# Wider token tiles in two sub-tiles for the ConvFFN of a two-layer decoder step on eight cores

## The chip, the cores and the metric

The kernel runs as one program on the eight cores of one Trainium2 chip. Each core works on its own tokens and its own copy of the weights' stream; there is no exchange between cores. The metric is the device time in microseconds (us) of the slowest core. A core has TensorE (PE, matmuls, with its weight loads shown apart as PEld), VectorE (DVE), ScalarE (ACT), GpSimd (POOL, used here only to issue DMAs that convert float32 weights to bfloat16 on the way) and SyncE (SP, other DMAs).

## The reference

Two layers; each is an attention and gMLP block and then a gated ConvFFN. The change is in the second part alone:

```python
def _layer(x, c, pos, attend, conv_prev, p):
    ...
    h = _rmsnorm(x, p['g_ffn']) * (1 + sc_f) + sh_f
    hu = h @ p['w_ffn_in']                       # 1024 -> 2*2816
    ext = jnp.concatenate([conv_prev.astype(hu.dtype), hu], axis=1)
    conv = p['conv_b'] + sum(p['conv_w'][j] * ext[:, j:j + t] for j in range(CONV_W))   # CONV_W = 3
    gate, up = jnp.split(conv, 2, axis=-1)
    x = x + g_f * ((jax.nn.silu(gate) * up) @ p['w_ffn_out'])
    return x, k, v, vg, ext[:, -(CONV_W - 1):]
```

It is applied to four prompts of 4096 tokens (half a prompt for each core, with 384 tokens ahead of it that are computed again) and to 128 sample sequences of 8 tokens (16 sequences, so 128 tokens, for each core), which have their own convolution cache.

## The kernel before

Features lie on the 128 partitions and tokens along the free dimension. The residual stream `XT` stays in SBUF; the weights do not fit beside it and are streamed.

**The FFN of a layer.** The prompt tokens (2304 in layer 0, 2176 in layer 1) are cut into tiles of 510: four full ones and a rest of 264 (layer 0) or 136 (layer 1). The 128 sample tokens go with the last tile. For each tile there are three steps:

- `ffn_norm` (through `norm_mod`): one ACT square of the tile, eight matmuls with ones for the sum, Ln and Exp on ACT, and eight pairs of a DVE scalar_tensor_tensor (called stt below) and an ACT Identity that write `hF1`. With the sample tokens it is done once more for them, with DVE alone in place of the pairs. The scratch of the square lies over `cgt`/`cut`, so it waits for the end of the pass 1 before it.
- `ffn_pass1`: a loop over 22 feature blocks f. One POOL DMA brings a block of w_ffn_in into one of six buffers `WG`; 16 matmuls of 512 columns (8 for the gate half, 8 for the up half) fill two PSUM banks; for each half ACT writes the scaled middle tap and two stt on DVE add the other two taps; then ACT's Silu and one DVE product into `actT`. The two pairs of banks and the buffers `cgt`, `cut` alternate with f. In the last tile each half also has 8 matmuls of 128 columns for the sample tokens, ACT copies (`cvp`, `ext`), an ACT Identity, a DVE copy, two stt of 128 columns and another DVE copy (`cvs`), and there is a second Silu and product.
- `ffn_pass2`: a loop over 8 output blocks m. One POOL DMA brings a block of w_ffn_out into one of three buffers `WD`; 22 matmuls over the tile's columns (with the 128 sample columns in the same matmul) into bank 4 or 5; one stt on DVE adds the result into `XT`, and two small DVE operations do so for the sample tokens.

The norm of tile i+1 stands between pass 1 and pass 2 of tile i. In layer 0 `mod1_piece` (one POOL DMA of w_ada, 8 tiny matmuls, one DVE operation of 17 columns) is called for every second f until 48 of them are done.

**What sets the order.** `Sched` reorders operations in the attention regions, but the FFN sets `S.reorder = False`: there every engine runs its operations as the code writes them, and one that waits holds all that stands behind it on that engine. The POOL queue is in order too: a DMA into a buffer waits until the matmuls that read it are done. Tokens such as "ps4" or "hF" stand for whole buffers, so a reader of `hF1` waits for the last writer of any part of it. Nearly all instructions are issued from one-line helpers: matmuls at L461, ACT at L469, DVE at L472 (tensor_tensor), L476 and L478 (tensor_scalar), L481 (stt) and L484 (copy), DMAs at L457. So groups of the profile are told apart by their shapes. All big buffers are carved from one tensor, `sb_OV`.

Of the kernel before, what the change touches and what calls it, by code (L numbers as in the profile page):

```python
# [8 lines left out]
BF16 = mybir.dt.bfloat16  # L9
# [6 lines left out]
NPT = NB * 128  # L16
# [300 lines left out]
def build_nc():  # L317
# [4 lines left out]
    with st:  # L322
# [105 lines left out]
        actT = cb.take([NF, 510], BF16)  # L428
        NWG, NWD = 6, 3
        WG = [cb.take([8, 256], BF16) for _ in range(NWG)]  # L430
        WD = [cb.take([NF, 128], BF16) for _ in range(NWD)]
        hF1 = cb.take([8, 640], BF16)
# [380 lines left out]
        def ffn_norm(l, ti, t0, W, first, samp_too):  # L813
            xtok = "XTf%d" % ti
            if first:
                memset(hF1[:, :, 0:2], 0.0, ["hF"])
            else:
                cp(hF1[:, :, 0:2], hsave[:, :, :], ["hsave"], ["hF"])
            norm_mod(l, xtok, t0, W, False, 24, hF1, 2, "hF", xsqF, CCT, lnF, rstdF, tmpF, PS[6], "ps6")
            if first:  # L820
                c0 = 2 + (384 - 2 - t0)
                ts(hF1[:, :, c0:c0 + 2], hF1[:, :, c0:c0 + 2], mcore[:, 0:1], None, ALU.mult, None, ["hF", "mcore"], ["hF"])
            cp(hsave[:, :, :], hF1[:, :, W:W + 2], ["hF"], ["hsave"])
            if samp_too:
                norm_mod(l, "XTs", SOFF, 128, True, 24, hF1, 512, "hF", xsqF, CCT, lnF, rstdF, tmpF, PS[6], "ps6")

        def ffn_pass1(l, ti, t0, W, last, samp_too):
            NW = W + 2
            ht = "hF"
            for f in range(NF):  # L830
                if l == 0 and f % 2 == 0:
                    mod1_piece()
# [5 lines left out]
                par = f % 2  # L838
                cg, cu = cgt[par], cut[par]
                for half, (psb, ct, dst) in enumerate(((PS[2 * par], "ps%d" % (2 * par), cg), (PS[2 * par + 1], "ps%d" % (2 * par + 1), cu))):  # L840
                    j = half * NF + f
                    for k in range(8):
                        mm(psb[:, 0:NW], WG[ws][:, k, half * 128:half * 128 + 128], hF1[:, k, 0:NW], k == 0, k == 7, [wt, ht], [ct])
                    dtok = "c%d_%d" % (half, par)
                    act(dst[:, 0:W], psb[:, 2:NW], AF.Identity, [ct, "small"], [dtok], bias=conv_bT[:, l, j:j + 1], scale=conv_wT[:, l, 2, j:j + 1])
                    stt(dst[:, 0:W], psb[:, 1:NW - 1], conv_wT[:, l, 1, j:j + 1], dst[:, 0:W], ALU.mult, ALU.add, [ct, dtok, "small"], [dtok])
                    stt(dst[:, 0:W], psb[:, 0:NW - 2], conv_wT[:, l, 0, j:j + 1], dst[:, 0:W], ALU.mult, ALU.add, [ct, dtok, "small"], [dtok])
                    if last:
                        act(cvp[:, j, :], psb[:, NW - 2:NW], AF.Copy, [ct], ["cvp"])
                    if samp_too:  # L850
                        ps2nd = PS[4 + half]
                        c2 = "ps%d" % (4 + half)
                        for k in range(8):
                            mm(ps2nd[:, 0:128], WG[ws][:, k, half * 128:half * 128 + 128], hF1[:, k, 512:640], k == 0, k == 7, [wt, ht], [c2])
                        ex = ext[half]
                        et = "ext%d" % half
                        act(ex[:, :, 2:10], ps2nd[:, 0:128].rearrange("p (s t) -> p s t", t=8), AF.Copy, [c2], [et])
                        cp(ex[:, :, 0:2], ccS[:, j, :].rearrange("p (s r) -> p s r", r=2), ["ccS"], [et])
                        d3 = dst[:, 512:640].rearrange("p (s t) -> p s t", t=8)
                        act(d3, ex[:, :, 2:10], AF.Identity, [et, "small"], [dtok], bias=conv_bT[:, l, j:j + 1], scale=conv_wT[:, l, 2, j:j + 1])  # L860
                        stt(d3, ex[:, :, 1:9], conv_wT[:, l, 1, j:j + 1], d3, ALU.mult, ALU.add, [et, dtok, "small"], [dtok])
                        stt(d3, ex[:, :, 0:8], conv_wT[:, l, 0, j:j + 1], d3, ALU.mult, ALU.add, [et, dtok, "small"], [dtok])
                        cp(cvs[:, j, :].rearrange("p (s r) -> p s r", r=2), ex[:, :, 8:10], [et], ["cvs"])
                act(cg[:, 0:W], cg[:, 0:W], AF.Silu, ["c0_%d" % par], ["c0_%d" % par])
                tt(actT[:, f, 0:W], cg[:, 0:W], cu[:, 0:W], ALU.mult, ["c0_%d" % par, "c1_%d" % par], ["actT%d" % f])
                if samp_too:
                    act(cg[:, 512:640], cg[:, 512:640], AF.Silu, ["c0_%d" % par], ["c0_%d" % par])
                    tt(actT[:, f, W:W + 128], cg[:, 512:640], cu[:, 512:640], ALU.mult, ["c0_%d" % par, "c1_%d" % par], ["actT%d" % f])

        def ffn_pass2(l, ti, t0, W, samp_too):  # L870
            xtok = "XTf%d" % ti
            WT = W + (128 if samp_too else 0)
            for m in range(8):
# [5 lines left out]
                yb = PS[4 + m % 2]  # L879
                yt = "ps%d" % (4 + m % 2)  # L880
                for f in range(NF):
# [226 lines left out]
```

## Time and profile before

| | us |
|---|---|
| median of two timed runs (2741.75 and 2756.66) | 2749.2 |
| the profiled execution, its own time | 2737.73 |
| its span on the slowest core (2), and on the quickest | 2736.2, 2713.8 |
| PE busy, DVE busy, ACT busy in that span | 1994.0 (73%), 1626.3 (59%), 1261.2 (46%) |
| FFN of layer 0, from its first square to its last update | 702.9 to 1463.1 |
| FFN of layer 1 | 1995.8 to 2711.5 |
| DMAs for w_ffn_in and w_ffn_out | 220 and 80 |

Times in the rows are us from the span's start, on core 2. Busy time of PE is modelled, as matmuls are pipelined; the clock column is the share of full TensorE speed that was granted (0.5 is 1.2 GHz, 1.0 is 2.4 GHz). The page's own division into 40 slices mixes stages here, so the FFN was cut into its stages by the starts of the squares.

### The profile page before, as it was taken

The numbers are of one execution on the slowest core, as the hardware profiler recorded it, in microseconds if no ns is written. First come the engines' busy times: TensorE is split into PE (matmuls) and PEld (weight loads), VectorE is DVE, ScalarE is ACT, GpSimd is POOL, SyncE is SP. The second block draws the span as 40 slices with busy tenths as digits, with TensorE's granted clock in tenths as the row PEclk, the third lists the DMA queues.
The fourth block names the chain that finished last, engine by engine and source line by source line (L and its number), as shares of the span: only waits on it lengthen the run. The fifth ranks groups of instructions, "written<-read, shape, count | busy, mean of one in ns | idle before, by whom it ended". The sixth has DMA issues, their size and how long they took to land.

```text
span 2736.2 us, 35958 instructions; the slowest of 8 cores (2713.8 to 2736.2 us)
## 1 busy us (share of the span) xinstructions
PE 1994.0 (73%) x12720; PEld 1105.6 (40%) x12720; DVE 1626.3 (59%) x3519; ACT 1261.2 (46%) x2552; POOL 197.5 (7%) x376
## 2 busy tenths in 40 slices
PE   0117777886789898978553778878678989898664
PEld 0114444454434343434331454545433434343553
DVE  0026766665685858584662666676567667675552
ACT  0026676663453535352431766666345344443440
POOL 0000000000112111111000000000010101111000
PEclk9999888796799999989886897888679999998656
DMA  8660000001679898988436100000175959595646
GB/s 188 139 129 9 5 9 5 5 8 33 120 135 154 142 158 139 158 139 146 75 66 129 38 5 5 9 5 6 33 125 101 169 101 169 101 170 91 119 86 195
DMA packets 67987, 247.20 MB, mean 90 GB/s; under 512 B 8672, under 2 KB 17376, under 8 KB 64736
## 3 DMA queue, kind: packets, MB, share of 16 engines
q0 software_dynamic: 53120, 213.61, 46.3%
q1 hardware_dynamic: 14688, 31.29, 3.4%
q8 instruction: 102, 1.67, 0.2%
q14 instruction: 77, 0.63, 0.1%
HBM read 446.70 MB, written 11.76 MB: 168 GB/s over the span
## 4 chain that ended last, share of the span: by engine, by line
PE 43%; DVE 18%; ACT 16%; DMA 15%; issue 6%; POOL 0%; DVEq 0%; ACTq 0%; SPq 0%; POOLq 0%
PE ps L461 43%; ACT sb_OV L469 15%; DVE sb_OV L481 8%; DMA sb_OV<-w_ffn_in 6%; DVE sb_OV L472 5%; DMA sb_XT<-xT 3%; DMA sb_OV<-w_in 3%; DMA sb_OV<-w_ffn_out 2%; DMA sb_OV<-w_ada 1%; ACT L469 1%; DVE sb_OV L484 1%; DVE sb_OV L478 1%; DVE sb_XT L481 1%; DVE sb_OV L490 1%; DVE sb_MOD L478 0%
## 5 line engine op out<-in xcount | busy, mean ns | idle before, releaser
L461 PE MATMUL ps<-sb_OV 128*128 128x512 bf16 (+10 forms) x10740 | 1854.3, 330 | 437.9 <-ACT sb_OV L469 232.6
L461 PEld LDWEIGHTS ps<-sb_OV 128*128 128x128 bf16 (+2 forms) x10740 | 992.7, 108 | 1237.1 <-ACT sb_OV L469 274.3
L481 DVE SCALAR_TENSOR_TENSOR sb_OV<-ps,sb_small,sb_OV 128x510 f32<-128x510 f32 (+4 forms) x1004 | 644.4, 654 | 154.8 <-ACT sb_OV L469 128.9
L469 ACT ACTIVATE sb_OV<-ps 128x256 bf16<-128x256 f32 (+7 forms) x898 | 320.6, 379 | 375.3 <-PE ps L461 264.3
L469 ACT ACTIVATE sb_OV<-ps,sb_small 128x510 f32<-128x510 f32 (+2 forms) x440 | 307.1, 716 | 386.9 <-PE ps L461 385.8
L469 ACT ACTIVATE sb_OV<-sb_OV 128x510 f32<-128x510 f32 (+6 forms) x759 | 319.9, 432 | 351.0 <-DVE sb_OV L481 239.6
L472 DVE TENSOR_TENSOR sb_OV<-sb_OV 128x510 bf16<-128x510 f32 (+8 forms) x664 | 333.9, 503 | 58.1 <-ACT sb_OV L469 25.3
L481 DVE SCALAR_TENSOR_TENSOR sb_XT<-ps,sb_MOD,sb_XT 128x256 f32<-128x256 f32 (+4 forms) x224 | 122.7, 548 | 324.6 <-PE ps L461 324.3
L461 PE MATMUL ps<-sb_OV,sb_ones 128*64 128x256 bf16 (+6 forms) x816 | 129.0, 307 | 107.0 <-ACT sb_OV L469 107.0
L481 DVE SCALAR_TENSOR_TENSOR sb_OV<-sb_XT,sb_MOD,sb_OV 128x256 f32<-128x256 f32 (+4 forms) x240 | 123.9, 536 | 99.6 <-ACT sb_OV L469 91.9
L472 DVE TENSOR_TENSOR sb_OV<-ps,sb_OV 128x256 bf16<-128x256 f32 (+4 forms) x235 | 107.1, 456 | 88.7 <-ACT sb_OV L469 58.7
L457 POOL DMA_DIRECT2D sb_OV<-w_ffn_in x220 | 117.3, 541 | 491.9 <-PE ps L461 435.7
L469 ACT ACTIVATE sb_OV<-sb_OV,sb_MOD 128x256 bf16<-128x256 f32 (+4 forms) x240 | 132.1, 550 | 37.3 <-DVE sb_OV L481 22.1
L469 ACT ACTIVATE sb_OV<-sb_XT 128x2048 bf16<-128x2048 f32 (+4 forms) x34 | 71.6, 2105 | 141.9 <-DVE sb_MOD L478 90.3
L461 PEld LDWEIGHTS ps<-sb_OV,sb_ones 128*64 128x64 bf16 (+1 forms) x816 | 76.2, 138 | 135.2 <-ACT sb_OV L469 113.0
L469 ACT ACT_TABLE_LOAD x91 | 116.8, 1283 | 8.6 <-DVE sb_OV L481 5.9
L461 PE MATMUL ps<-sb_scT,sb_OV 128*128 128x17 bf16 x384 | 10.9, 175 | 138.1 <-ACT sb_scT L469 101.1
L481 DVE SCALAR_TENSOR_TENSOR sb_OV<-sb_OV,sb_small 128x128 f32<-128x128 f32 x176 | 61.9, 352 | 53.6 <-ACT sb_OV L469 50.4
L457 POOL DMA_DIRECT2D sb_OV<-w_ffn_out x80 | 42.6, 538 | 568.5 <-PE ps L461 511.9
L472 DVE TENSOR_TENSOR sb_OV<-sb_OV,sb_msk 128x512 bf16<-128x512 bf16 (+1 forms) x152 | 60.2, 427 | 27.1 <-ACT sb_OV L469 17.1
L490 DVE TENSOR_REDUCE sb_OV<-sb_OV 128x4 f32<-128x512 f32 x74 | 50.5, 683 | 37.0 <-ACT sb_OV L469 36.3
L461 PEld LDWEIGHTS ps<-sb_scT,sb_OV 128*128 128x128 bf16 x384 | 10.6, 104 | 138.4 <-issue 102.0
(45 smaller groups left out, 469.5 us busy)
## 6 DMA issues: line engine op xcount, KB each, us to landing
sb_OV<-w_ffn_in POOLq DMA_DIRECT2D x220, 512.0 KB, 12.0
sb_OV<-w_ffn_out POOLq DMA_DIRECT2D x80, 704.0 KB, 8.5
sb_OV<-w_ada POOLq DMA_DIRECT2D x4, 3072.0 KB, 35.6
sb_WA<-w_ada POOLq DMA_DIRECT2D x48, 256.0 KB, 12.0
sb_XT<-xT SPq DMA_DIRECT2D x8, 1280.0 KB, 6.9
yT<-sb_XT SPq DMA_DIRECT2D x1, 8192.0 KB, 21.8
sb_OV<-w_in POOLq DMA_DIRECT2D x8, 960.0 KB, 8.3
sb_OV<-w_out POOLq DMA_DIRECT2D x2, 2048.0 KB, 19.4
```

The costliest lines, as they stand in the source:

```text
L457: S.op(eng, lambda e: e.dma_start(out=out, in_=in_), reads, writes, chan=chan, cost=(1.0 if eng == "pool" else 0.15), lat=2.0 + nbytes / 2 ...
L461: S.op("pe", lambda e: e.matmul(out, lhsT, rhs, start=start, stop=stop), reads, writes, cost=0.035 + fsz(rhs) * 0.0006)
L469: S.op("act", lambda e: e.activation(out, in_, func, **kw), reads, writes, cost=0.22 + fsz(out) * 0.00085)
L472: S.op(eng, lambda e: e.tensor_tensor(out, in0, in1, op), reads, writes, cost=0.2 + fsz(out) * 0.00105)
L478: S.op(eng, lambda e: e.tensor_scalar(out, in0, s1, s2, op0, op1), reads, writes, cost=0.2 + fsz(out) * 0.00105)
L481: S.op(eng, lambda e: e.scalar_tensor_tensor(out, in0, scalar, in1, op0, op1), reads, writes, cost=0.2 + fsz(out) * 0.00105)
L484: S.op(eng, lambda e: e.tensor_copy(out, in_), reads, writes, cost=0.2 + fsz(out) * 0.00105)
L490: S.op("dve", lambda e: e.reduce_sum(out, in_, AX.X), reads, writes, cost=0.2 + fsz(in_) * 0.00105)
```

## The change

The tile width becomes 768 tokens, as `WMAX`. A tile is two sub-tiles of 384 (in layer 1 the last tile has 640 tokens, two of 320). So layer 0 has three tiles (768 each) and layer 1 has three (768, 768, 640), against five each before. One block of w_ffn_in serves both sub-tiles, and so does one of w_ffn_out. There are 132 and 48 of these DMAs, against 220 and 80. To make room, `WG` has three buffers, not six, and `WD` two, not three. The norm is done for the two sub-tiles one after the other. In pass 1 everything is done once for each sub-tile; the sample tokens' part goes with the last sub-tile of the last tile. In pass 2 each sub-tile and the sample tokens have their own 22 matmuls and their own bank. `mod1_piece` is called for every f, still 48 times.

```diff
-        actT = cb.take([NF, 510], BF16)
-        NWG, NWD = 6, 3
+        WMAX = 768
+        HS = 2 + WMAX
+        actT = cb.take([NF, WMAX + 128], BF16)
+        NWG, NWD = 3, 2
...
-            norm_mod(l, xtok, t0, W, False, 24, hF1, 2, "hF", xsqF, CCT, lnF, rstdF, tmpF, PS[6], "ps6")
+            for (t0, W) in subs:
+                norm_mod(l, xtok, t0, W, False, 24, hF1, 2 + (t0 - T0), "hF", xsqF, CCT, lnF, rstdF, tmpF, PS[6], "ps6")
...
             for f in range(NF):
-                if l == 0 and f % 2 == 0:
+                if l == 0:
                     mod1_piece()
...
-                par = f % 2
-                cg, cu = cgt[par], cut[par]
+                for si, (t0, W) in enumerate(subs):
+                    off = t0 - T0
+                    NW = W + 2
+                    lastsub = (si == len(subs) - 1)
+                    par = p1ctr[0] % 2
+                    p1ctr[0] += 1
+                    cg, cu = cgt[par], cut[par]
...
-                        mm(psb[:, 0:NW], WG[ws][:, k, half * 128:half * 128 + 128], hF1[:, k, 0:NW], k == 0, k == 7, [wt, ht], [ct])
+                            mm(psb[:, 0:NW], WG[ws][:, k, half * 128:half * 128 + 128], hF1[:, k, off:off + NW], k == 0, k == 7, [wt, ht], [ct])
...
-                    if samp_too:
+                        if samp_too and lastsub:
...
-                yb = PS[4 + m % 2]
-                yt = "ps%d" % (4 + m % 2)
-                for f in range(NF):
-                    mm(yb[:, 0:WT], WD[ds_][:, f, :], actT[:, f, 0:WT], f == 0, f == NF - 1, [dtk, "actT%d" % f], [yt])
-                xupdate(l, xtok, m, 40, yb[:, 0:W], t0, W, False, yt, None)
+                groups = [(t0 - T0, W, t0, False) for (t0, W) in subs]
                 if samp_too:
-                    xupdate(l, "XTs", m, 40, yb[:, W:W + 128], SOFF, 128, True, yt, tmpF[0])
+                    groups.append((Wtot, 128, SOFF, True))
+                for (off, W, t0, issamp) in groups:
+                    yb = PS[4 + p2ctr[0] % 2]
+                    yt = "ps%d" % (4 + p2ctr[0] % 2)
+                    p2ctr[0] += 1
+                    for f in range(NF):
+                        mm(yb[:, 0:W], WD[ds_][:, f, :], actT[:, f, off:off + W], f == 0, f == NF - 1, [dtk, "actT%d" % f], [yt])
...
-                W = min(510, NPT - t)
-                tiles.append((t, W))
-                t += W
+                Wb = min(WMAX, NPT - t)
+                h1 = (Wb // 2 + 1) // 2 * 2
+                tiles.append([(t, h1), (t + h1, Wb - h1)])
+                t += Wb
```

The first place is VectorE in the last tile of layer 0, in pass 1. The names are those of the profile: `sb_OV<-ps` with `sb_small` is a tap of the convolution out of PSUM, the rows of 128 are the sample tokens'. One block f of the kernel before:

```order
L481 SCALAR_TENSOR_TENSOR sb_OV<-ps,sb_small,sb_OV 128x264 x2
L484 COPY sb_OV<-sb_OV 128x16x2
L481 SCALAR_TENSOR_TENSOR sb_OV<-sb_OV,sb_small 128x128 x2
L484 COPY sb_OV<-sb_OV 128x32
L481 SCALAR_TENSOR_TENSOR sb_OV<-ps,sb_small,sb_OV 128x264 x2
L484 COPY sb_OV<-sb_OV 128x16x2
L481 SCALAR_TENSOR_TENSOR sb_OV<-sb_OV,sb_small 128x128 x2
L484 COPY sb_OV<-sb_OV 128x32
L472 TENSOR_TENSOR sb_OV<-sb_OV 128x264
L472 TENSOR_TENSOR sb_OV<-sb_OV 128x128
```

And one block f of the changed kernel, on the same engine at the same place:

```order
L483 SCALAR_TENSOR_TENSOR sb_OV<-ps,sb_small,sb_OV 128x384 x4
L474 TENSOR_TENSOR sb_OV<-sb_OV 128x384
L483 SCALAR_TENSOR_TENSOR sb_OV<-ps,sb_small,sb_OV 128x384 x2
L486 COPY sb_OV<-sb_OV 128x16x2
L483 SCALAR_TENSOR_TENSOR sb_OV<-sb_OV,sb_small 128x128 x2
L486 COPY sb_OV<-sb_OV 128x32
L483 SCALAR_TENSOR_TENSOR sb_OV<-ps,sb_small,sb_OV 128x384 x2
L486 COPY sb_OV<-sb_OV 128x16x2
L483 SCALAR_TENSOR_TENSOR sb_OV<-sb_OV,sb_small 128x128 x2
L486 COPY sb_OV<-sb_OV 128x32
L474 TENSOR_TENSOR sb_OV<-sb_OV 128x384
L474 TENSOR_TENSOR sb_OV<-sb_OV 128x128
```

All five operations of the first sub-tile stand ahead of the sample tokens' sequence, none between its steps, and the sequence itself is as it was, on wider operands.

The second place is TensorE in layer 0, where a pass 1 ends and the norm of the next tile and the pass 2 follow (`sb_ones` marks the norm's matmuls). Before, between two middle tiles:

```order
L461 MATMUL ps<-sb_scT,sb_WA 128x17 x8
L461 MATMUL ps<-sb_OV 128x512 x32
L461 MATMUL ps<-sb_OV,sb_ones 128x510 x8
L461 MATMUL ps<-sb_OV 128x510 x176
L461 MATMUL ps<-sb_scT,sb_WA 128x17 x8
```

In the changed kernel, ahead of the last tile:

```order
L463 MATMUL ps<-sb_OV 128x386 x32
L463 MATMUL ps<-sb_OV,sb_ones 128x384 x16
L463 MATMUL ps<-sb_OV,sb_ones 128x128 x8
L463 MATMUL ps<-sb_OV 128x384 x352
L463 MATMUL ps<-sb_scT,sb_WA 128x17 x8
```

The 352 matmuls of pass 2 now stand behind the norm matmuls of both sub-tiles (and ahead of the last tile of those of the sample tokens too), not of one.

## Rows read from the trace of the kernel before

**Rows 1.** Stages of the FFN: busy us per engine, then clock, DMA share, GB/s.

```profile
807.50:943.80 136.30, 122.67 (x624) 55.49 (x624) 92.29 (x139) 60.49 (x79) 21.74 (x41) 0.96 0.91 148
...
1269.00:1430.10 161.10, 91.36 (x747) 64.96 (x745) 100.98 (x313) 72.27 (x221) 12.20 (x23) 0.83 0.48 86
...
2099.50:2229.40 129.90, 119.69 (x536) 51.69 (x536) 89.48 (x129) 57.07 (x79) 15.91 (x30) 0.96 0.80 134
...
2539.10:2683.10 144.00, 86.19 (x721) 72.73 (x718) 86.13 (x309) 65.24 (x221) 10.07 (x19) 0.53 0.48 86
2683.10:2711.50 28.40, 20.13 (x155) 15.54 (x155) 7.27 (x24) 0.00 (x0) 2.65 (x5) 0.94 0.83 151
```

**Rows 2.** Timeline, layer 1, VectorE in a full tile's pass 1: start, us.

```profile
2191.91 0.69 DVE L472 TENSOR_TENSOR sb_OV<-sb_OV 128x510 bf16<-128x510 f32 x1
2192.52 2.97 DVE L481 SCALAR_TENSOR_TENSOR sb_OV<-ps,sb_small,sb_OV 128x510 f32<-128x510 f32 x4
2195.59 0.69 DVE L472 TENSOR_TENSOR sb_OV<-sb_OV 128x510 bf16<-128x510 f32 x1
```

**Rows 3.** Groups by shape, layer 0's FFN: count, busy us, mean ns, idle before.

```profile
L481 DVE SCALAR_TENSOR_TENSOR sb_OV<-ps,sb_small,sb_OV 128x264 f32<-128x264 f32 x88 | 43.2, 491 | 5.3 <-ACT sb_OV L469 3.2 <-PE ps L461 0.2
...
L472 DVE TENSOR_TENSOR sb_OV<-sb_OV 128x264 bf16<-128x264 f32 x22 | 9.5, 433 | 1.1 <-ACT sb_OV L469 0.9
```

**Rows 4.** Waits of TensorE, first four tiles of layer 0: us, times, longest.

```profile
PE ps L461 <- DMA sb_OV<-w_ffn_in: 18.6, 25, 1.4
```

**Rows 5.** Timeline, layer 0's last tile, one block f: start, us.

```profile
1306.59 0.55 ACT L469 ACTIVATE sb_OV<-ps,sb_small 128x264 f32<-128x264 f32 x1
...
1307.18 1.02 DVE L481 SCALAR_TENSOR_TENSOR sb_OV<-ps,sb_small,sb_OV 128x264 f32<-128x264 f32 x2 [0.17 <-ACT sb_OV L469]
...
1313.64 0.31 ACT L469 ACTIVATE sb_OV<-sb_OV 128x128 f32<-128x128 f32 x1 [1.03 <-DVE sb_OV L472]
1313.86 0.55 ACT L469 ACTIVATE sb_OV<-ps,sb_small 128x264 f32<-128x264 f32 x1
```

**Rows 6.** Timeline, the norms and what follows them: start, us.

```profile
702.91 3.60 ACT L469 ACTIVATE sb_OV<-sb_XT 128x4080 bf16<-128x4080 f32 x1 [8.68 <-DVE sb_XT L472]
...
712.27 6.42 ACT L469 ACTIVATE sb_OV<-sb_OV,sb_MOD 128x510 bf16<-128x510 f32 x8 [0.82 <-DVE sb_OV L481]
...
719.10 6.26 PE L461 MATMUL ps<-sb_OV 128*128 128x512 bf16 x17 [8.30 <-DVE sb_OV L476]
...
1215.88 1.97 ACT L469 ACTIVATE sb_OV<-sb_XT 128x2112 bf16<-128x2112 f32 x1 [1.66 <-DVE sb_OV L484]
...
1225.95 1.04 ACT L469 ACTIVATE sb_OV<-sb_XT 128x1024 bf16<-128x1024 f32 x1
...
1227.87 12.47 PE L461 MATMUL ps<-sb_OV 128*128 128x510 bf16 x46
...
2099.54 3.60 ACT L469 ACTIVATE sb_OV<-sb_XT 128x4080 bf16<-128x4080 f32 x1 [1.66 <-DVE sb_OV L484]
...
2106.52 48.67 PE L461 MATMUL ps<-sb_OV 128*128 128x510 bf16 x223
...
2145.16 0.75 DVE L481 SCALAR_TENSOR_TENSOR sb_XT<-ps,sb_MOD,sb_XT 128x510 f32<-128x510 f32 x1 [4.06 <-PE ps L461]
...
2147.62 1.53 DVE L481 SCALAR_TENSOR_TENSOR sb_OV<-ps,sb_small,sb_OV 128x510 f32<-128x510 f32 x2 [1.72 <-ACT sb_OV L469]
```

**Rows 7.** Timeline, last tile of layer 1: short matmuls, a w_ffn_out issue, its wait.

```profile
2543.74 1.10 PE L461 MATMUL ps<-sb_OV 128*128 128x128 bf16 x16 [1.61 <-ACT sb_OV L469]
...
2684.09 0.54 POOL L457 DMA_DIRECT2D sb_OV<-w_ffn_out  x1 [45.23 <-PE ps L461]
...
2690.67 2.65 PE L461 MATMUL ps<-sb_OV 128*128 128x264 bf16 x22 [2.24 <-DMA sb_OV<-w_ffn_out]
```

**Rows 8.** The page's DMA issues: times, KB of each, median us to landing.

```profile
sb_OV<-w_ffn_in POOLq DMA_DIRECT2D x220, 512.0 KB, 12.0
sb_OV<-w_ffn_out POOLq DMA_DIRECT2D x80, 704.0 KB, 8.5
```

## What the change will do to the time, predicted from these rows

> **What bounds the kernel now.** I read the stages first. In a full tile TensorE is busy for 122.67 of 136.30 us in layer 0 and 119.69 of 129.90 in layer 1, and the DMA engines for 0.91 and 0.80 of it [rows 1]. That looks like a kernel bound by TensorE with a heavy weight stream, where fewer loads might help. Two finer views say otherwise. In layer 1, a step of pass 1 takes 2195.59 - 2191.91 = 3.68 us, and VectorE fills it without a gap: 0.61 from the start of the product to the first stt, and 3.07 for four stt [rows 2]. TensorE needs less: pass 2 runs its 176 matmuls of 510 columns in 2145.16 - 2106.52 = 38.6 us, 0.219 us each [rows 6], so 16 of 512 columns need 3.5. VectorE sets the pace of pass 1. DMA does bound a little: in the first four tiles of layer 0 TensorE waits 18.6 us for w_ffn_in [rows 4]. In the last tile nothing is full. A block f takes 7.27 us there, from one ACT Identity to the same one of the next f [rows 5], and 22 of them are the 161.1 us of that stage; TensorE is busy for 57% of it. That is a chain between ACT and VectorE, and its length hardly depends on width: 264 tokens cost 161.1, 136 tokens 144.0 [rows 1].
>
> **Full tiles, pass 1.** An stt of 264 columns takes 0.491 [rows 3], one of 510 takes 2.97 / 4 = 0.743 [rows 2]: 1.03 ns a column, and some 0.22 us that do not depend on width. The product goes from 0.69 to 0.433, 1.05 ns a column. At 384 columns an stt step is 0.768 - 126 x 0.00103 = 0.638 and the product 0.61 - 0.13 = 0.48. A sub-tile costs 4 x 0.638 + 0.48 = 3.03 us, against 16 x 0.219 x 386/510 = 2.65 on TensorE. VectorE remains the bound, with a larger share of fixed cost: 7.9 ns a token, where it was 7.2. A pass 1 of 44 sub-tile steps is 133.4, and with the 0.7 us by which the old one (2147.62 to 2229.4, 81.8 us) exceeds 22 x 3.68, 134.1. Per layer, two of these replace four of 81.8: 268.2 - 327.2 = **-59**. In layer 0 the DMA waits also go. A tile there takes 6.4 us more than in layer 1 [rows 1]; some 2 of it are the `mod1_piece` operations, which stay, so three tiles give back **-13**. Layer 1's weights came in time: nothing to gain.
>
> A rule speaks against this change: the Trainium skill ("VectorE: DVE Perf Modes", on the TRN2 errata) wants tiles of 512 elements or more, because each instruction pays a fixed latency. Its table would make that latency smaller than the rows do: (120 + 384)/0.96 cycles, 0.53 us, for an stt from PSUM, an estimate from that page. By it a sub-tile would need about 2.6 us on VectorE, TensorE would set the pace, and the first rival below would be the forecast. The trace does not agree, since the same table gives 0.66 us at 510 columns where the row has 0.743.
>
> **The last tile, pass 1.** It grows from 264 to 768 tokens (layer 0) and from 136 to 640 (layer 1). The order shows the first sub-tile's five DVE operations as a block ahead of the sample tokens' chain, with none in the chain's gaps. So they add up. For two sub-tiles of 384, from the last Silu of the f before: 0.22 to the first Identity, then 0.59 + 0.11 (it is wider) to the first stt [rows 5], 0.92 in all. Then 3.03 for the first sub-tile, under which the second one's Identity and TensorE's work lie. Then the chain as it stands, 1307.18 to 1313.64, 6.46, with four wider stt (4 x 0.124) and a wider product (0.13): 7.09. That is 11.04 per f, 242.9 for 22, against 161.1: **+82**. For 320: 0.86 + 2.70 + 6.75 = 10.31, 226.8 against 144.0: **+83**. The same sum for the old widths gives 7.27 for 264 by construction and 6.50 for 136, where 144.0/22 = 6.55 was measured, so I trust it. Bounds: if TensorE's work showed fully, the clock rival below; if the chain absorbed the block, the second rival.
>
> **Pass 2.** TensorE's time goes with columns: two passes of 768 at 38.6 x 768/510 = 58.1. The sample tokens get matmuls of their own. 16 of 128 columns took 1.10 us [rows 7], so 22 take 1.5 per m where 128 columns had been added to longer ones. Layer 0: 2 x 58.1 + 8 x (7.26 + 1.5) = 186.3, before 4 x 38.6 + 33.0 (1430.1, where the stage before it ends [rows 1], to 1463.1) = 187.4: **-1**. Layer 1: 116.2 + 8 x (6.06 + 1.5) = 176.7, before 154.4 + 28.4 = 182.8: **-6**, since the old last tile waited for w_ffn_out [rows 7].
>
> **Norms.** TensorE stands still from the square to the first matmul that needs the result. Between tiles this was 2106.52 - 2099.54 = 7.0; now pass 2 stands behind both sub-tiles' sums, and the second square waits on ACT behind eight Identities of the first. From square to the end of the Identities 15.8 us passed at 510 columns (702.91 to 718.69) and 10.1 at 264 (1215.88 to 1225.95) [rows 6], so 12.9 at 384 and 11.4 at 320. Then a square (2.8) and eight slow-clock matmuls (3.4 x 384/510 = 2.6): 18.3 for 7.0. The first norm of a layer took 16.2 and takes 2 x 12.9 + 0.4 = 26.2. The last one took 12.0 (10.1 + 1.9 for the sample tokens), and takes 27.7. Layer 0: 72.2, before 16.2 + 3 x 7.0 + 12.0 = 49.2. Layer 1: 26.2 + 18.3 + 24.7 = 69.2, before 16.2 + 21.0 + 9.0 = 46.2. Against that two transitions from pass 2 to pass 1 of 2.5 us fall away, and the first fill is 1 shorter: **+17** in each layer.
>
> **Fewer buffers.** w_ffn_in: a DMA issued when f-3 is done has two steps of 6.1 us, 12 us, and its median landing was 12.0 with up to six in flight [rows 8]; with at most three it is shorter. I price it at nothing; the cover is those two steps, and each us of lateness would cost up to 88 us over the full tiles if it came at every f. w_ffn_out is closer. With two buffers the DMA for m+2 is issued about 0.5 us after m's matmuls end and must land within one m, 7.26 us. A lone one took 6.58 (2684.09 to 2690.67) [rows 7]; the median of all is 8.5 [rows 8]. That is 7.1 against 7.26: just in time. Six steps in each of four full passes are exposed, 24 in all. Bounds: 0 (6.58) and 24 x 1.7 = 42 (8.5). I take 0.2 each, **+5**, as a lone DMA is nearest to 6.58. The Trainium skill ("DMA: Bandwidth & Descriptors", two cost components) has about 2 us fixed and 436 GB/s, an estimate of 3.7 us here; by it the +5 falls away. The rows say nearly twice that, and I keep them.
>
> **Sum.** Layer 0: -59 - 13 + 82 - 1 + 17 = +26. Layer 1: -59 + 83 - 6 + 17 = +35. With 5 for w_ffn_out, +66 on the profiled execution's 2737.7: 2804. The timed median is 11.5 higher, 2749.2, which would make it 2815. I give 2808 for the median, between the two, as one execution does not tell which of them the next runs resemble. The gain is real (layer 0's DMA waits, fewer transitions), but the change moves 500 tokens per layer from tiles where a token costs 7.2 ns on VectorE into the one that is bound by latency, and doubles each norm's chain.
>
> **Rivals.** *TensorE sets the pace of pass 1*: if VectorE's steps shrank more than the two rows of widths say, a sub-tile would take 2.65, not 3.03: 176 x 0.38 = 67 less, **2741**, no slower than before. It decides from a fixed part below 0.13 us per instruction; the 0.22 between 264 and 510 columns speaks against it. Chance 0.05. *The chain's gaps absorb the first sub-tile*: 44 x 3.03 = 133 less, **2675**. That needs operations out of program order. Chance 0.03. *w_ffn_out comes late*: at the median landing of 8.5, **2846**. For it: the margin of 0.1 us. Against: that median is of transfers that overlapped. Chance 0.15. *The clock*: in the last tile the granted clock was 0.83 in layer 0 and 0.53 in layer 1 [rows 1], after TensorE had idled in every step. At half speed (3.4/8 = 0.425 us per 510 columns [rows 6]) one f would need 32 x 0.322 + 16 x 0.14 = 12.5 us on TensorE, over the chain's 11.04, and 10.8 over 10.31 in layer 1: +33 and +11, **2852**. The same could come in full tiles, where TensorE now idles 0.4 us per sub-tile. For it: 0.53. Against: TensorE would then be busy throughout, and in busy stages the rows grant 0.95 and more. Chance 0.15.
>
> **Numbers.** My own case has 0.60, with a range of 2785 to 2830; 0.02 is left for anything else. The range that takes in the two costly rivals is 2775 to 2860. What a measurement can tell here is about 2%, so 2804 is the border. My case lies across it, a little more above than below: 0.32 of its 0.60, and with the two costly rivals 0.62 for slower. Within 2%: 0.35. Faster: 0.03.
>
> **What would show it.** Right: sub-tile steps of 3.03 us in layer 1 with VectorE without gaps; last-tile steps of 11.0 and 10.3; some 18 us from the square to pass 2 between tiles; TensorE's waits for w_ffn_in gone in layer 0; m steps of 7.3 in pass 2. Wrong: steps of 2.7 with TensorE full (first rival); last-tile steps near 8 (second); m steps of 9 that wait for w_ffn_out (third); matmuls of 386 columns at 0.32 us in the middle of a pass 1 (fourth).

## The result, and the profile after

The changed kernel takes 2805.8 us (median; 2800.5 is the lowest), the kernel before, timed beside it, 2741.2. The ratio is 1.022, with a 95% interval of 1.018 to 1.026. So it is slower, by about 60 us (0.022 of 2741); whether by more than 2% is left open by the interval. (On one of the chips used below, four cores of the kernel before ran at a lower clock throughout, so runs from there are given as times, without a ratio.) The profiled executions say the same: 2795.53 against 2737.73, 57.8 more. Here is the head of the page of the changed kernel, on its slowest core (7); the cores are within 2781.1 to 2794.0.

```profile
span 2794.0 us, 39221 instructions; the slowest of 8 cores (2781.1 to 2794.0 us)
## 1 busy us (share of the span) xinstructions
PE 1967.6 (70%) x14144; PEld 1199.5 (43%) x14144; DVE 1664.5 (60%) x3763; ACT 1270.3 (45%) x2698; POOL 133.3 (5%) x256
...
sb_OV<-w_ffn_in POOLq DMA_DIRECT2D x132, 512.0 KB, 6.2
sb_OV<-w_ffn_out POOLq DMA_DIRECT2D x48, 704.0 KB, 6.5
```

The change does what it says: 180 weight loads in place of 300, and each lands sooner, a w_ffn_in block in 6.2 us where it took 12.0 [rows 8]. Nothing waits for w_ffn_in any more. The time is lost elsewhere. This is the table of stages of the changed kernel, with the columns of [rows 1]: pass 1 of the first tile with its norm (layer 0), norm with pass 2 and the next pass 1, the norm ahead of the last tile, the last tile's pass 1 in layer 0, and then the last tile's pass 1 in layer 1.

```profile
697.00:864.00 167.00, 133.40 (x896) 75.63 (x896) 138.28 (x260) 91.31 (x155) 24.25 (x46) 0.90 0.70 118
864.00:1083.00 219.00, 189.85 (x1248) 109.17 (x1248) 149.05 (x278) 92.82 (x157) 27.42 (x52) 0.94 0.62 106
1083.00:1110.00 27.00, 5.88 (x21) 2.48 (x21) 9.89 (x17) 19.33 (x24) 0.00 (x0) 0.50 0.00 0
...
1174.00:1416.00 242.00, 168.73 (x1093) 97.49 (x1090) 176.59 (x421) 114.97 (x287) 11.83 (x23) 0.89 0.31 53
...
2484.00:2711.00 227.00, 130.62 (x1072) 89.10 (x1069) 161.45 (x418) 108.00 (x287) 11.10 (x21) 0.99 0.30 51
```

Three things stand out. The last tile's pass 1 takes 242 us in layer 0 and 227 in layer 1, against 161.1 and 144.0. For 27 us ahead of it TensorE works for 5.9 and its clock is at the lower level. And the DMA engines, at 0.91 and 0.80 in a full tile before, are at 0.62 to 0.70, and the time did not fall with them.

**A full tile's pass 1.** The timeline of VectorE in layer 1:

```profile
2099.76 2.44 DVE L483 SCALAR_TENSOR_TENSOR sb_OV<-ps,sb_small,sb_OV 128x384 f32<-128x384 f32 x4
2102.31 0.56 DVE L474 TENSOR_TENSOR sb_OV<-sb_OV 128x384 bf16<-128x384 f32 x1
2102.78 2.44 DVE L483 SCALAR_TENSOR_TENSOR sb_OV<-ps,sb_small,sb_OV 128x384 f32<-128x384 f32 x4
2105.33 0.56 DVE L474 TENSOR_TENSOR sb_OV<-sb_OV 128x384 bf16<-128x384 f32 x1
```

A sub-tile step is 2105.33 - 2102.31 = 3.02 us with no gap, where [rows 2] had 3.68 for 510 tokens. TensorE waits 0.1 to 0.4 us for VectorE at each step or two. VectorE is still the bound.

**The last tile's pass 1.** The timeline of one block f in layer 0; the rows of the sample tokens are those with 128x128, 128x2 and 128x32:

```profile
1306.20 1.22 ACT L471 ACTIVATE sb_OV<-ps,sb_small 128x384 f32<-128x384 f32 x2
...
1306.89 2.45 DVE L483 SCALAR_TENSOR_TENSOR sb_OV<-ps,sb_small,sb_OV 128x384 f32<-128x384 f32 x4 [0.27 <-ACT sb_OV L471]
...
1308.41 8.11 PE L463 MATMUL ps<-sb_OV 128*128 128x386 bf16 x48 [2.76 <-DVE sb_OV L483]
...
1309.44 0.56 DVE L474 TENSOR_TENSOR sb_OV<-sb_OV 128x384 bf16<-128x384 f32 x1
...
1309.91 1.26 DVE L483 SCALAR_TENSOR_TENSOR sb_OV<-ps,sb_small,sb_OV 128x384 f32<-128x384 f32 x2
...
1312.33 0.74 DVE L483 SCALAR_TENSOR_TENSOR sb_OV<-sb_OV,sb_small 128x128 f32<-128x128 f32 x2 [0.56 <-ACT sb_OV L471]
...
1316.92 0.31 ACT L471 ACTIVATE sb_OV<-sb_OV 128x128 f32<-128x128 f32 x1 [1.05 <-DVE sb_OV L474]
...
1317.14 1.22 ACT L471 ACTIVATE sb_OV<-ps,sb_small 128x384 f32<-128x384 f32 x2
```

From one pair of Identities to the next, 10.94 us, where [rows 5] had 7.27. The first sub-tile's block runs from 1306.89 to 1309.91, 3.02 us, with no operation of the samples inside; behind it stands the old chain with its old gaps. In layer 1 the POOL issues of w_ffn_in are 10.3 apart on the mean (2505.49 to 2669.89, 16 blocks).

**A norm between tiles.** ACT and TensorE, layer 0:

```profile
864.68 2.77 ACT L471 ACTIVATE sb_OV<-sb_XT 128x3072 bf16<-128x3072 f32 x1 [1.38 <-DVE sb_OV L486]
...
872.01 5.53 ACT L471 ACTIVATE sb_OV<-sb_OV,sb_MOD 128x384 bf16<-128x384 f32 x8 [0.69 <-DVE sb_OV L483]
...
877.44 2.75 ACT L471 ACTIVATE sb_OV<-sb_XT 128x3072 bf16<-128x3072 f32 x1
...
880.25 2.74 PE L463 MATMUL ps<-sb_OV,sb_ones 128*128 128x384 bf16 x8 [10.01 <-ACT sb_OV L471]
...
882.78 9.46 PE L463 MATMUL ps<-sb_OV 128*128 128x384 bf16 x49
```

Pass 2 starts 882.78 - 864.68 = 18.1 us after the first square; it was 7.0 [rows 6]. The second square waits on ACT for the eight Identities, and TensorE waits 10.01 for it (the row with `sb_ones` is that square's sum).

**What TensorE waits for** in the two FFNs and the attention between them: us in total, times, longest.

```profile
PE ps L463 <- ACT sb_OV L471: 252.6, 141, 10.1
PE ps L463 <- DVE sb_OV L483: 143.0, 185, 2.9
...
PE ps L463 <- DMA sb_OV<-w_ffn_out: 10.4, 7, 2.2
```

### The profile page after: what moved, and what is told of

Read it like the earlier page. It is cut to its first block, busy times and chain, and to the rows that moved or that the text cites. A ratio compares the mean times of both kernels' runs of the same rounds, so it can differ in the third digit from the quotient of the medians.

```text
span 2794.0 us, 39221 instructions; the slowest of 8 cores (2781.1 to 2794.0 us)
## 1 busy us (share of the span) xinstructions
PE 1967.6 (70%) x14144; PEld 1199.5 (43%) x14144; DVE 1664.5 (60%) x3763; ACT 1270.3 (45%) x2698; POOL 133.3 (5%) x256
## 3 DMA queue, kind: packets, MB, share of 16 engines
q0 software_dynamic: 35840, 144.40, 30.1%
## 4 chain that ended last, share of the span: by engine, by line
PE 34%; DVE 28%; ACT 18%; DMA 10%; issue 9%; DVEq 0%; ACTq 0%; SPq 0%; POOLq 0%
PE ps L463 34%; DVE sb_OV L483 17%; ACT sb_OV L471 17%; DVE sb_OV L474 6%; DMA sb_XT<-xT 3%; DMA sb_OV<-w_in 3%; DMA sb_OV<-w_ffn_out 2%; DMA sb_OV<-w_ada 1%; ACT L471 1%; DVE sb_OV L480 1%; DVE sb_OV L486 1%; DVE sb_XT L483 1%; DVE sb_OV L492 1%; DVE sb_MOD L478 0%; DVE sb_MOD L480 0%
## 5 line engine op out<-in xcount | busy, mean ns | idle before, releaser
L463 PE MATMUL ps<-sb_OV 128*128 128x386 bf16 (+10 forms) x12148 | 1827.1, 305 | 490.7 <-ACT sb_OV L471 170.1
L483 DVE SCALAR_TENSOR_TENSOR sb_OV<-ps,sb_small,sb_OV 128x384 f32<-128x384 f32 (+3 forms) x1180 | 675.6, 588 | 147.0 <-ACT sb_OV L471 120.7
L471 ACT ACTIVATE sb_OV<-sb_OV 128x256 f32<-128x256 f32 (+6 forms) x805 | 328.3, 418 | 432.8 <-DVE sb_OV L483 319.4
L471 ACT ACTIVATE sb_OV<-ps 128x256 f32<-128x256 f32 (+8 forms) x900 | 321.0, 378 | 422.6 <-PE ps L463 266.0
L471 ACT ACTIVATE sb_OV<-ps,sb_small 128x384 f32<-128x384 f32 (+1 forms) x528 | 321.6, 649 | 249.4 <-PE ps L463 249.4
L474 DVE TENSOR_TENSOR sb_OV<-sb_OV 128x384 bf16<-128x384 f32 (+5 forms) x708 | 340.5, 481 | 61.6 <-ACT sb_OV L471 23.9
L483 DVE SCALAR_TENSOR_TENSOR sb_XT<-ps,sb_MOD,sb_XT 128x256 f32<-128x256 f32 (+3 forms) x240 | 126.0, 525 | 331.5 <-PE ps L463 331.4
L463 PE MATMUL ps<-sb_OV,sb_ones 128*64 128x256 bf16 (+5 forms) x832 | 128.1, 302 | 132.8 <-ACT sb_OV L471 132.8
L483 DVE SCALAR_TENSOR_TENSOR sb_OV<-sb_XT,sb_MOD,sb_OV 128x256 f32<-128x256 f32 (+3 forms) x256 | 127.1, 516 | 108.2 <-ACT sb_OV L471 100.2
L471 ACT ACTIVATE sb_OV<-sb_OV,sb_MOD 128x256 bf16<-128x256 f32 (+3 forms) x256 | 136.6, 534 | 38.7 <-DVE sb_OV L483 21.9
L463 PE MATMUL ps<-sb_scT,sb_OV 128*128 128x17 bf16 x384 | 10.9, 175 | 139.3 <-ACT sb_scT L471 102.0
L474 DVE TENSOR_TENSOR sb_OV<-sb_OV,sb_msk 128x512 bf16<-128x512 bf16 (+1 forms) x152 | 60.1, 426 | 26.7 <-ACT sb_OV L471 18.0
L463 PEld LDWEIGHTS ps<-sb_scT,sb_OV 128*128 128x128 bf16 x384 | 10.6, 104 | 139.5 <-issue 102.9
```

The costliest lines, as they stand in the source:

```text
L463: S.op("pe", lambda e: e.matmul(out, lhsT, rhs, start=start, stop=stop), reads, writes, cost=0.035 + fsz(rhs) * 0.0006)
L471: S.op("act", lambda e: e.activation(out, in_, func, **kw), reads, writes, cost=0.22 + fsz(out) * 0.00085)
L474: S.op(eng, lambda e: e.tensor_tensor(out, in0, in1, op), reads, writes, cost=0.2 + fsz(out) * 0.00105)
L483: S.op(eng, lambda e: e.scalar_tensor_tensor(out, in0, scalar, in1, op0, op1), reads, writes, cost=0.2 + fsz(out) * 0.00105)
```

## The experiments

All are edits of the changed kernel or of the kernel before, with the whole computation kept. Four of them (the third buffer, the small buffers, the norms inside pass 2 of the changed kernel, the steps in the gaps) ran on one chip, where the kernel before took 2737.0, so that the changed one, which was not timed there, is put at 1.0221 x 2737 = 2797.5, an estimate that the differences below go by.

**A third buffer for w_ffn_out**, with room made by scratch of 384 columns.

```diff
-        NWG, NWD = 3, 2
+        NWG, NWD = 3, 3
...
-        lnF = cb.take([510], F32)
+        lnF = cb.take([384], F32)
```

> The changed kernel with three buffers for w_ffn_out, not two (room made by cutting scratch to 384 columns; all operations stay). My account: in the changed kernel TensorE waits 10.4 us for w_ffn_out, in steps of m that are 7.2 us long while a DMA needs 0.5 + 6.5 us or a little more. With three buffers a DMA has two steps, so these waits go and nothing else: 8 to 12 us less than the changed kernel, about 2796, ratio to the kernel before 1.018. Rival: late DMAs are what makes the changed kernel slow (lateness spread over many steps, hidden in other names): 30 us or more less.

Measured: 2789.6, ratio 1.019 (1.018 to 1.021), so about 8 us less. The waits of TensorE for w_ffn_out are gone from its list, and the one for VectorE is as before, in the same stretch:

```profile
PE ps L463 <- ACT sb_OV L471: 220.0, 117, 10.1
PE ps L463 <- DVE sb_OV L483: 143.1, 188, 2.9
```

The lateness was real, of the size of its row (10.4), and a small part of the 60. The wait for ACT is 32.6 us less here, and not by the buffer: 30.7 of it are in the last tile of layer 1 (11.6 for 42.3), where the granted clock was lower and TensorE itself slower, in blocks of the same length (10.25 for 10.28 us). That is slack that changes hands, and no time won.

**The small buffers alone**, on the kernel before.

```diff
-        NWG, NWD = 6, 3
+        NWG, NWD = 3, 2
```

> The kernel before (tiles of 510) with the changed kernel's buffers alone: three for w_ffn_in, two for w_ffn_out. My account, that the wider tile is what lets few buffers do: a w_ffn_out DMA (0.5 + 6.5 us) must fit in one m of 4.8 us, so 2.2 us are lost in each of six steps of eight full passes (106 us), and more per step in the two short last ones (some 48); w_ffn_in has two steps of 3.68 us less 0.5 against 6.2 us or more when several are in flight, 0 to 1 us per f (0 to 170). Together 2890 to 3070. Rival: buffers do not matter here at either width, 2741 as before.

Measured: 2891.8, ratio 1.056 (1.054 to 1.058), some 154 us more, so at the low end. TensorE's waits for the two streams up to 2900 us, from a profiled execution of 2958.5 us, longer than the timed ones:

```profile
PE ps L461 <- DMA sb_OV<-w_ffn_out: 81.2, 39, 5.3
...
PE ps L461 <- DMA sb_OV<-w_ffn_in: 25.5, 35, 2.2
```

To the end of the run w_ffn_out has 92.7; before it was 11.6, and w_ffn_in 19.2. So w_ffn_out costs more than w_ffn_in, as expected, but less than I had put on it (106 + 48). These waits account for 87 of the 154 us; the rest I have not traced. The same two w_ffn_out buffers cost 8 us in the changed kernel, and its three for w_ffn_in no wait at all. The steps there are longer (6.1 us for 3.7 in pass 1, 7.2 for 4.8 in pass 2), so the same number of buffers covers 1.5 to 1.6 times the time; that this is the whole reason is argued, not shown. Fewer buffers and more reuse belong together.

**Width without reuse**: the kernel before with tiles of 384 tokens, six of them in each layer, its own buffers kept (6 and 3), and every tile with its own stream of weights. (`actT` is two columns wider, for 384 and 128 tokens.)

```diff
-        actT = cb.take([NF, 510], BF16)
+        actT = cb.take([NF, 512], BF16)
...
-                W = min(510, NPT - t)
+                W = min(384, NPT - t)
```

> The kernel before with tiles of 384 and its own six and three buffers: the changed kernel's width without its reuse of weights. My account: VectorE could do a step in 3.02 us, but one w_ffn_in block per step asks the DMA engines for more than they gave before (they were 0.91 busy in layer 0 at 3.73 us a step with half a w_ada piece, about 3.0 us per block), so steps are 3.0 to 3.3 us in layer 1 and 3.7 in layer 0, TensorE waits for w_ffn_in, and pass 2 waits for w_ffn_out at 4.3 us a step where TensorE needs 3.6. Sum 90 more in layer 0 and 65 in layer 1: about 2895 (2830 to 2930). Rival: the weights keep up, and only the narrower steps and the shorter norms count: about 2790.

Measured: 2900.5, without a ratio. Its pass 1 step, where the weights are in time, is the same 3.02 us: the timeline of VectorE at the head of a pass 1 in layer 1, and TensorE's waits:

```profile
2248.41 0.56 DVE L472 TENSOR_TENSOR sb_OV<-sb_OV 128x384 bf16<-128x384 f32 x1
2248.88 2.44 DVE L481 SCALAR_TENSOR_TENSOR sb_OV<-ps,sb_small,sb_OV 128x384 f32<-128x384 f32 x4
2251.43 0.56 DVE L472 TENSOR_TENSOR sb_OV<-sb_OV 128x384 bf16<-128x384 f32 x1
```

```profile
PE ps L461 <- DMA sb_OV<-w_ffn_in: 75.7, 69, 2.5
...
PE ps L461 <- DMA sb_OV<-w_ffn_out: 17.6, 21, 3.2
```

So sub-tiles of 384 cost what they cost by their width. Without the reuse the narrow tile takes some 95 us more than the changed kernel did on another chip, of the size of these two waits (93). The two kernels differ in more than the reuse: this one has six norms of one sub-tile in each layer where the changed one has three of two, and its last tile has 384 or 256 tokens, not 768 or 640. So the 95 is no clean price of the reuse.

**The norms inside pass 2**: the norm of the first sub-tile behind m = 0, of the second behind m = 2, of the sample tokens behind m = 4.

```diff
+            for si, (t0, W) in enumerate(subs):
+                if si:
+                    yield
                 norm_mod(l, xtok, t0, W, False, 24, hF1, 2 + (t0 - T0), "hF", ...)
...
+                if gen is not None and m % 2 == 0:
+                    next(gen, None)
...
-                if not last:
-                    ffn_norm(l, ti + 1, tiles[ti + 1], False, ti + 1 == nt_ - 1)
-                ffn_pass2(l, ti, subs, last)
+                gen = None if last else ffn_norm(l, ti + 1, tiles[ti + 1], False, ti + 1 == nt_ - 1)
+                ffn_pass2(l, ti, subs, last, gen)
```

> The changed kernel with the norm of the next tile written into pass 2, one sub-tile after m = 0 and one after m = 2 (the sample tokens' after m = 4), not ahead of it. Same operations. My account, that TensorE stands still for 18 us at each of two norms per layer (28 at the last): these 46 us per layer go, and some 3 us per piece come back since VectorE's updates then queue behind the norm's steps and a PSUM bank comes free late. Net 25 to 40 per layer, 50 to 80 in all: about 2740. Rival: the norms are hidden or their time comes back in full as late banks: 2800.

Measured: 2704.9, ratio 0.988 (0.986 to 0.990), 93 us less than the changed kernel and 32 less than the one before. The same place as above, in its timeline:

```profile
864.85 3.91 PE L463 MATMUL ps<-sb_OV 128*128 128x384 bf16 x23 [1.83 <-DVE sb_OV L474]
864.89 2.77 ACT L471 ACTIVATE sb_OV<-sb_XT 128x3072 bf16<-128x3072 f32 x1 [1.38 <-DVE sb_OV L474]
...
868.60 1.46 PE L463 MATMUL ps<-sb_OV,sb_ones 128*128 128x384 bf16 x8
...
869.90 14.72 PE L463 MATMUL ps<-sb_OV 128*128 128x384 bf16 x88
...
894.08 11.21 PE L463 MATMUL ps<-sb_OV 128*128 128x384 bf16 x68 [1.01 <-DVE sb_XT L483]
```

Pass 2 runs when the square starts, not 18.1 us behind it; the sums take 1.46 us for 2.74, as the clock stays up, and the price is some waits of 1 us where an update of `XT` stands on VectorE behind the norm's operations. More came than I had expected (50 to 80). The whole stall goes: from square to pass 2 the changed kernel needs 18.1 and 27.6 us in layer 0, 18.1 and 24.7 in layer 1 (2396.01 to 2420.70), 88.5 in all, and some 1.3 for each restart at the lower clock (the 49 matmuls from 882.78 take 9.46, where the rate of 14.72 for 88 gives 8.2). That is 94. The sums and the small waits take back some 15 of it. What pays for them is seen ahead of the square, here at the second norm of layer 0 (its square starts at 1064.04; the view begins at 1060):

```profile
1059.73 2.44 PE L463 MATMUL ps<-sb_OV 128*128 128x384 bf16 x14
1064.00 3.91 PE L463 MATMUL ps<-sb_OV 128*128 128x384 bf16 x23 [1.83 <-DVE sb_OV L474]
```

The matmuls of 384 columns are pass 2's. 21 of them, 3.6 us, run while VectorE still finishes the last block of pass 1, and the 22nd waits for the last product. In the changed kernel the norm's sums stand ahead of them in TensorE's queue and wait for the square, so nothing runs there. Four times some 3.5 us are 14. From the square to the first Identity of the next pass 1 it makes 61.8 us for 80.8 in layer 0 and 61.6 for 82.5 in layer 1. So putting the norm into pass 2 has two gains, the stall and an early start of pass 2.

**The first sub-tile's steps in the gaps of the sample chain.** The two sub-tiles of the last tile are issued in turn, with a change-over at each point where VectorE would wait for ACT.

```diff
                             act(ex[:, :, 2:10], ps2nd[:, 0:128].rearrange(...), AF.Copy, [c2], [et])
+                            yield
                             cp(ex[:, :, 0:2], ccS[:, j, :].rearrange(...), ["ccS"], [et])
...
                             act(d3, ex[:, :, 2:10], AF.Identity, [et, "small"], [dtok], ...)
+                            yield
                             stt(d3, ex[:, :, 1:9], ...)
...
+                if samp_too:
+                    run_gens([first_sub(*subs[0]), sub_steps(1, *subs[1])])
```

> The changed kernel with, in pass 1 of the last tile alone, the first sub-tile's VectorE steps written between the steps of the sample tokens' chain, not as a block ahead of it. Same operations. My account: a step f of the last tile is block plus chain (10.9 and 10.2 us), and the chain has gaps of 0.4 and 0.56 us in which VectorE waits for ScalarE. Three of the four are filled, so a step takes about 9.6 and 8.9: 1.35 x 44 = 59 us less, about 2746. Rival: something else sets this step (TensorE at half clock, ScalarE's own sum): the step and the time stay, 2800.

Measured: 2765.5, ratio 1.010 (1.008 to 1.012), 32 us less than the changed kernel. That is little more than half of the 59 that I had expected. The block f in layer 0 is 10.1 us on the mean (10.94), in layer 1 9.4 (10.3), its blocks between 7.2 and 10.6, some 0.9 x 44 = 39 us; TensorE's waits for w_ffn_out grew from 10.4 to 15.7. The timeline shows what is left over:

```profile
1303.62 0.53 ACT L471 ACTIVATE sb_OV<-sb_OV 128x384 f32<-128x384 f32 x1
1304.18 0.56 DVE L474 TENSOR_TENSOR sb_OV<-sb_OV 128x384 bf16<-128x384 f32 x1 [0.82 <-ACT sb_OV L471]
...
1304.87 0.50 ACT L471 ACTIVATE sb_OV<-sb_OV,sb_small 128x128 f32<-128x128 f32 x1 [0.72 <-DVE sb_OV L486]
```

The product of the first sub-tile was to fill a gap, but it needs a Silu that stands on ACT behind the samples' copies, so VectorE waits 0.82 us for it and the chain comes later. An operation moved into a gap brings its own inputs' path with it.

**The scheduler in the FFN.** The changed kernel with the list order of the attention regions in the FFN too.

```diff
-            S.reorder = False
+            S.reorder = True
```

> The changed kernel with the list scheduler on in the FFN (S.reorder = True), so each engine's order comes from the planner's costs within its window. My account: the planner does by itself what two hand edits did (norm matmuls inside pass 2, sub-tile steps inside the chain) in part, for 60 to 130 us less than the changed kernel: 2680 to 2745. Rival: its order in the full tiles is worse than the written one, and the time is 2800 or more.

Measured: 2815.4, without a ratio, about 10 more than the changed kernel (its profiled span is 16.2 more). My theory, that the free order would win in the last tile and lose nothing, was wrong in its second half. VectorE's timeline in a full tile of layer 0, and below it two issues of w_ffn_in in the last one:

```profile
800.71 1.27 DVE L483 SCALAR_TENSOR_TENSOR sb_OV<-ps,sb_small,sb_OV 128x384 f32<-128x384 f32 x2
803.12 1.27 DVE L483 SCALAR_TENSOR_TENSOR sb_OV<-ps,sb_small,sb_OV 128x384 f32<-128x384 f32 x2 [1.15 <-ACT sb_OV L471]
804.43 0.56 DVE L474 TENSOR_TENSOR sb_OV<-sb_OV 128x384 bf16<-128x384 f32 x1
804.90 1.26 DVE L483 SCALAR_TENSOR_TENSOR sb_OV<-ps,sb_small,sb_OV 128x384 f32<-128x384 f32 x2
...
807.32 1.27 DVE L483 SCALAR_TENSOR_TENSOR sb_OV<-ps,sb_small,sb_OV 128x384 f32<-128x384 f32 x2 [1.01 <-ACT sb_OV L471]
```

```profile
1293.98 0.53 POOL L459 DMA_DIRECT2D sb_OV<-w_ffn_in  x1 [8.30 <-PE ps L463]
1302.82 0.53 POOL L459 DMA_DIRECT2D sb_OV<-w_ffn_in  x1 [8.31 <-PE ps L463]
```

In the last tile a block is 8.84 us, not 10.9: some 2.1 x 22 = 46 us won, and in layer 1 (8.3 for 10.3) about as much. But a full tile's sub-tile step is 4.20 us, not 3.02. VectorE's order is the same there, four stt and the product, but ACT now has the Silu ahead of the up half's Identity. The Silu needs the gate half's stt, so VectorE waits 1.0 to 1.15 us for that Identity in each step. In layer 1 a block of a full tile takes 7.6 and 8.1 us in the two tiles, for 6.0. The norms' stall shrinks too; TensorE's waits for ACT fell from 252.6 to 147.4. By the squares' starts all this adds up: from one tile's first square to the next one's, the full tiles take 45.1 and 34.9 us more in layer 0 and 30.1 and 19.1 in layer 1, 129 in all, and the two last tiles with their norms and passes 64.8 and 52.1 less, 117. The two nearly cancel. A schedule that suits one stage undoes the other; the free order in the last tile alone was not run.

**The kernel before with its norms inside pass 2** (the same edit, on the kernel before). First on the chip without ratios:

> The kernel before with the norm of the next tile written into pass 2 after m = 0 (the sample tokens' after m = 2). Same operations. My account: in each layer TensorE stood still for 3 x 7.0 and 12.0 us in norms and some 2 us each in the ends of pass 1, 33 to 41 us; most of it goes, with 1 to 3 us back per norm: 55 to 75 less, about 2675, and so the two-sub-tile kernel with the same edit (2705) stays behind it by the width and the last tile's chain. Rival: at one tile per norm little is left to win, since pass 2 is short and its banks come free late: 2720 or more.

Measured: 2731.8, a time without a ratio. On another chip:

> The kernel before with the norms inside pass 2, once more, beside the kernel below on the same chip, since the first comparison had no undisturbed run of the kernel before. By the undisturbed cores there (2679 against 2740): ratio 0.978, about 2680. Rival: those cores were not typical, and the ratio is 0.985 or more.

Measured: 2675.5, ratio 0.978 (0.975 to 0.980), 64 us less than before. The rows of before give 3 x 7.0 + 12.0 in layer 0 and 21.0 + 9.0 in layer 1, 63. So the norms' stall is a price that both kernels pay. With it gone from both, the wide tile is slower by 0.9879/0.9775, 1.1%: about 29 us, about half of the 60. The other half was the norm: moving it brought 93 us in the one and 64 in the other.

**All three mends together** (third buffer, norms in pass 2, steps in the gaps). The first time without a ratio:

> The changed kernel with three edits of this study at once: three buffers for w_ffn_out, the norms inside pass 2, the first sub-tile between the chain's steps in the last tile. If they touch different places, their gains add: 16, 101 and 40 us of 2806, so about 2650, ratio to the kernel before 0.967. Rival: they overlap (w_ffn_out's waits hid under the norms' late banks), 2665 or more.

Measured: 2668.4. And on the chip of the kernel before with its norms moved:

> The changed kernel with all three edits (third buffer for w_ffn_out, norms inside pass 2, first sub-tile between the chain's steps), once more. First time 2665. Expected ratio 0.973, so a little ahead of the kernel before with its norms moved (0.978): the wide tile pays only once its own costs are taken away. Rival: the two are level, so the wide tile brings nothing even then.

Measured: 2663.5, ratio 0.972 (0.970 to 0.975), the fastest of all, faster than both kernels. Against the kernel before with the norms moved (0.978) the wide tile is ahead by 0.5%, and the intervals (0.970 to 0.975, 0.975 to 0.980) only just part. That is no comparison of width alone: the wide kernel has its last tile's order and a buffer mended too, and no run tries another order in the last tile of the kernel before, whose chain has the same gaps.

## Why the prediction was right, point by point

- **Full tiles, pass 1.** Predicted 3.03 us a sub-tile step, measured 3.02; a pass 1 of 134.1, measured 134.2 in layer 1 (2261.64 to 2395.83). TensorE waits at nearly each step and does not set the pace: the first rival fell, and with it the table of the Trainium skill ("VectorE: DVE Perf Modes", on the TRN2 errata) as a price list for this stt. The same page of the Trainium skill says that many small tiles pay a fixed latency in each, and tells it of operations that read SBUF. The trace agrees in the price, 7.9 ns a token for 7.2, and does not show the reason. In layer 0 a whole tile, from its first square to the next one's, takes 218.1 us, in layer 1 217.6, so the 6.4 us by which layer 0's tiles were longer before are all but gone, as the sum had it.
- **The last tile.** Predicted 11.04 and 10.31 a block, measured 10.94 and 10.28; predicted 242.9 and 226.8 for 22, measured 242 and 227. That the first sub-tile's five operations add up is seen in the timeline, and putting them into the gaps won only 0.9 of their 3.0 us. The second rival ("the gaps absorb it") asked for another order; two runs with another order took back 0.9 and 2.1 us of the 3.7 a block in layer 0, so as a mechanism it exists, and these two orders get at most some 90 us from it over both layers, not 133.
- **Norms.** Predicted 18.3 and 27.7 in layer 0, measured 18.1 and 27.6 (1082.79 to 1110.42). Predicted 26.2 for the first one, measured 26.15 in layer 1 (2013.99 to 2040.14).
- **Layer sums.** FFN of layer 0: 783.5 us (697.2 to 1480.7), 23.3 more, where 26 and 2.5 for w_ffn_out were predicted. Layer 1: 753.3, 37.6 more, against 35 and 2.5. Outside the FFN 3.1 less, which I don't explain: the first square comes 5.7 us earlier (697.24, 702.91), though the code ahead of it is the same. In all 57.8 on the profiled executions, predicted 66.
- **Pass 2 was a little mis-sized.** In layer 1 the one after the first tile took 63.7 us (2196.52 to 2260.2). Without its two waits for w_ffn_out (1.37 and 2.19) that is 60.1, against 58.1 in my sum. Most of the 2 is TensorE's restart at its lower clock after the norm, which I left out. It was balanced elsewhere: the last pass 2 of layer 0 took 64.4 us from the end of pass 1, not 70.1. Its step m is 8.38 (1429.85 to 1438.23), not 8.76, as I had priced the samples' 22 short matmuls by [rows 7], a stretch at the lower clock; and its first matmuls run before pass 1 has ended.
- **w_ffn_out.** Predicted 5 of waits, measured 10.4 in seven waits and 8 by the third buffer. The landings were 6.1 at the least and 6.5 at the median, so "just in time" was right, and the costly rival (1.7 us at each step) fell: the median of 8.5 that it went by was that of the kernel before, with more in flight. The estimate from the Trainium skill ("DMA: Bandwidth & Descriptors", two cost components), 3.7 us, is far from each of these landings.
- **The clock.** The rival wanted TensorE at its lower level all through the last tile. The granted clock there was 0.89 and 0.99, so the rival fell. The lower level came around the norms, 0.50 from 1083 to 1110; the sum had it in the norm's matmuls (2.6, measured 2.74) and not in the restart behind them.
- **Closer than its terms.** The 2808 is 2 us from the measured 2805.8, and that is in part luck. On the profiled executions the sum is 8 us too high, its errors are of both signs, and the 2808 itself was put between the sums by two readings of the kernel before, 2737.7 and 2749.2; its median came out at 2741.2.

What I had underrated is no step of the sum but a fact under it: the kernel before already lost 63 us at the same place, so about half of what the change costs is a stall that it enlarges, and that can be taken out of both kernels.

## What to carry to other kernels

Here enlarging a tile for weight reuse could win only the waits that the trace showed for those weights (18.6 us), though the DMA share was 0.91, and it was paid for wherever length does not scale with width. Look at three such places before: the fixed part of the bound engine's instruction, a latency-bound tail tile into which the new width moves work, and a serial chain in front of an in-order queue, which doubles with the sub-tiles. And if a serial chain is to be hidden, put it among independent work of the next stage, here pass 2, which brought more (64 and 93 us) than either tile did over the other.

## What the runs showed of the hardware

- **Fixed cost on VectorE is not the same for two operations of one width.** At 384 columns the product takes 0.56 us and an stt 0.61; at 128 columns the stt on SBUF operands is 0.351 in the last tile. By the widths 264, 384 and 510 ([rows 2, 3] and the rows above) both grow by about 1.04 ns a column, and what does not depend on width is about 0.22 us for the stt and 0.16 for the product, an estimate from these rows. The stt of 128 columns fits it (0.22 + 0.13), though it reads no PSUM.
- **The clock in the last tile did not follow the work.** In layer 1 it was 0.53 before [rows 1] and 0.99 after. With a third w_ffn_out buffer, where that stage's work is the same, it was 0.84, and the block took 10.25 us for 10.28: TensorE was slower there and waited 30.7 us less for ACT. In this stretch, where the chain of ACT and VectorE sets the step, the lower clock cost nothing. Why the grant differs stays open.
- **A shorter queue lands faster.** The same 512 KB block landed in 6.2 us at the median with three buffers and 12.0 with six; in the tiles of 384 without reuse, with six, it was 13.4. In the kernel before with three it was 6.4, at its full stream of weights (in the execution of 2958.5 us), so it is the number of buffers more than the smaller stream. So the landing time of a queue in the kernel before says little of the one after, where the number in flight changes.
